# A decoder step's output projections in column halves, the samples' tile second, TensorE fillers in the routing, and expert blocks with one backward stream

**Profiler page.** The page is one execution under the profiler, slowest core; times in us unless marked ns, Lnnn a source line. Parts: engine busy times, 40 slices in busy tenths (PEclk is TensorE's granted clock), DMA queues, the critical chain, the costliest instruction groups (busy, mean ns, idle before and its releaser), DMA issues. The chain is left out here.

```text
span 1137.0 us, 14995 instructions
## 1 busy us (share of the span) xinstructions
PE 1045.4 (92%) x4892; PEld 483.2 (42%) x4892; DVE 603.1 (53%) x1300; ACT 414.2 (36%) x920; POOL 121.9 (11%) x197
## 2 busy tenths in 40 slices
PE   4899989999999998979999999954999999999946
PEld 2464433344555445544444444432433333333312
DVE  2500799999899999676664233353122222222246
ACT  5421853540595533666776011120111111111113
POOL 0302000000000031330000000002011111111042
PEclk9899999999999998899999999975999999999988
DMA  8703516620500041562001122136988583776448
GB/s 336 244 9 96 222 46 255 220 77 0 112 1 1 1 139 34 168 194 47 1 1 38 37 74 75 61 134 232 377 335 339 206 310 129 265 271 243 185 149 345
DMA packets 72565, 170.81 MB, mean 150 GB/s; under 512 B 26567, under 2 KB 43063, under 8 KB 62121
## 3 DMA queue, kind: packets, MB, share of 16 engines
q1 hardware_dynamic: 57996, 122.77, 30.9%
q0 software_dynamic: 14496, 47.12, 11.5%
HBM read 237.18 MB, written 23.91 MB: 230 GB/s over the span
## 5 line engine op out<-in xcount | busy, mean ns | idle before, releaser
L1478 PE MATMUL psum<-mem 128*64 128x512 f32 x768 | 174.4, 608 | 1.6 <-ACT mem L1952 1.1
L1000 PE MATMUL psum<-mem 128*128 128x512 f32 (+1 forms) x384 | 147.8, 541 | 1.4 <-DVE mem L2020 0.8
L1020 PE MATMUL psum<-mem 128*128 128x512 f32 x320 | 140.7, 595 | 0.0
L1390 PE MATMUL psum<-mem 128*128 128x512 f32 x256 | 111.1, 592 | 0.6 <-issue 0.6
L1000 PEld LDWEIGHTS psum<-mem 128*128 128x128 f32 x384 | 71.6, 190 | 69.0 <-issue 58.8
L1478 PEld LDWEIGHTS psum<-mem 128*64 128x64 f32 x768 | 54.2, 140 | 103.8 <-issue 99.7
L1020 PEld LDWEIGHTS psum<-mem 128*128 128x128 f32 x320 | 59.9, 190 | 77.6 <-issue 76.3
L1502 PE MATMUL psum<-mem 128*64 128x512 f32 x384 | 87.6, 598 | 2.4 <-DVE mem L2534 2.4
L2542 DVE TENSOR_TENSOR mem<-psum,mem 128x256 f32<-128x256 f32 x24 | 10.2, 425 | 148.9 <-ACT mem L1960 148.9
L2116 DVE TENSOR_SCALAR_CACHE_REDUCE marks<-mem,top_try_low 128x384 uint16<-128x384 uint16 (+2 forms) x96 | 84.5, 942 | 0.6
L2116 DVE TENSOR_SCALAR_CACHE_REDUCE marks<-mem,top_try 128x384 bf16<-128x384 bf16 (+2 forms) x90 | 79.2, 942 | 0.5
(11 more groups left out here) (398 smaller groups left out, 1369.6 us busy)
## 6 DMA issues: line engine op xcount, KB each, us to landing
mem<-in_w_exp_gate SPq DMA_DIRECT2D x48, 1024.0 KB
mem<-in_w_exp_up SPq DMA_DIRECT2D x48, 1024.0 KB
mem<-in_w_exp_down SPq DMA_DIRECT2D x48, 1024.0 KB
mem<-in_w_ada SPq DMA_DIRECT2D x24, 1024.0 KB, 14.9
y_of_slot<-mem POOLq DMA_DIRECT2D x24, 512.0 KB, 4.0
mem<-in_x_prompt SPq DMA_DIRECT2D x16, 512.0 KB, 5.0
mem<-in_w_in SPq DMA_DIRECT2D x3, 2048.0 KB, 7.6
h_rows<-mem POOLq DMA_DIRECT2D x8, 512.0 KB, 2.9
```

Of the source, the lines that this page charges most:

```text
L1000: mm = pe.matmul(bank[0:rows(i), 0:width], h_t[:, k, cols(i)], w[:, k, 0:width], start=(k == 0), stop=(k == KT - 1))
L1020: mm = pe.matmul(bank[:, 0:n_t], w[:, k, c0:c0 + P], h_t[:, k, t0:t0 + n_t], start=(k == 0), stop=(k == KT - 1))
L1390: mm = pe.matmul(psum[0:r, 2 * (i % 2) + c, :], mix_t[:, k, cols(i)], w_out[:, k, c * 512:(c + 1) * 512], start=(k == 0), stop=(k == KT - 1))
L1478: mm = pe.matmul(psum[half_rows(half), 2 + u, :].rearrange("p (n f) -> p n f", n=2), x_slot_t[:, u, k, half_rows(half)], gate_up_w[2 * u + ...
```

**Timings so far.**

| | before |
|---|---|
| time, median of 3 (lowest to highest) | 1136.13 us (1135.29 to 1140.26) |
| profiled execution: its own time, its span | 1138.7 us, 1137.0 us |
| mean granted TensorE clock | 0.958 of full speed |
| TensorE busy | 1045.4 us, 92% of the span |
| VectorE, ScalarE, GpSimd busy | 603.1, 414.2, 121.9 us |

**Task.**

```python
def layer_forward(x, c, gla_state0, dsa_fn, ...):
    sh_a, sc_a, g_a, sh_m, sc_m, g_m = ada_modulation(c, w_ada, b_ada)
    h = modulate(rms_norm(x, norm1_g), sh_a, sc_a)
    ...
    mix = jnp.concatenate([gla_output(go, gr, gla_norm_g, x.dtype), dsa_fn(dq, dk, dv, iq, ik, iw)], axis=-1)
    x = x + g_a * (mix @ w_out)
    h2 = modulate(rms_norm(x, norm2_g), sh_m, sc_m)
    x = x + g_m * hmoe(h2, w_rg, b_rg, w_re, b_re, w_eg, w_eu, w_ed)
    return x, ...

def hmoe(h, ...):   # 4 groups of 4 experts: best group, then the best 2 experts in it
    ...
    for e in range(N_EXPERTS):          # 16 experts of width 256
        a = jax.nn.silu(h @ w_eg[e]) * (h @ w_eu[e])
        out = out + gates[..., e:e + 1].astype(h.dtype) * (a @ w_ed[e])
    return out
```

**Patch.** The projection of a tile is signalled after each half of 512 columns, and the gate, the addition, the squares, the modulation, the transposes and their copies work on such halves. The product with `gain2` is taken before the norm is known, so that one operation follows the reciprocal. The tiles go in the order 0, samples, 1 to 7. TensorE gets 3, 3 and 4 matmuls whose results nobody reads, after the last logits, after the experts' row, and ahead of the first transposes of the experts. The even steps' second half now walks the blocks backward from the last real one, the odd steps walk 12 to 23 and 24 to 35, and a block number is capped so that padding repeats a real block. So step 0 begins with experts 0 and 15 whatever the routing is, and both are loaded before it is known. The rows of the tail (`gate_m`, `final_g`) are loaded after the last logits, no longer behind the first gather. The slots' row numbers follow the new order of blocks in some more operations on 128x18 values.

```diff
-assert BLOCKS == 4 * STREAM
+assert BLOCKS == 4 * STREAM and NE > STREAM
+FAR = 2 * BLOCKS
-    block_start = BLK * np.array([STREAM * (2 * (j % 2) + half) + j // 2 for half in range(2) for j in range(STEPS)])
+    block_cap = BLK * np.array([(FAR if half else j // 2) if j % 2 == 0 else STREAM * (1 + half) + j // 2 for half in range(2) for j in range(STEPS)])
+    block_shift = -BLK * np.array([1 + j // 2 if j % 2 == 0 and half == 1 else STREAM + 1 for half in range(2) for j in range(STEPS)])
...
+        OUT_ORDER = (0, NT, *range(1, NT))
...
-            for i in range(TILES):
-                if i < 2:
+            for p, i in enumerate(OUT_ORDER):
+                if p < 2:
                     sp.wait_ge(s_qk, len(units))
                 else:
-                    sp.wait_ge(s_x1, i - 1)
-                sp.dma_start(x_again[0:rows(i), i % 2, :], x_dram(i)).then_inc(s_x[i % 2], 16)
+                    sp.wait_ge(s_x1, 2 * (p - 1))
+                sp.dma_start(x_again[0:rows(i), p % 2, :], x_dram(i)).then_inc(s_x[p % 2], 16)
...
-            sp.wait_ge(s_h2_turned, TILES)
-            sp.wait_ge(s_h2, TILES)
+            sp.wait_ge(s_out_projected, 2 * TILES)
+            load_gate_up(0, 1, NE - 1, {})
+            sp.wait_ge(s_h2, 2 * TILES)
             load_gate_up(0, 0, 0, {})
+            load_down(0, 1, NE - 1, {})
             load_down(0, 0, 0, {})
             sp.wait_ge(s_routed, EXPERTS_KNOWN)
...
-            fetch_gate_up(0)
             sp.wait_ge(s_xs[0], 16)
-            for j in range(STEPS):
+            fetch_gate_up(1)
+            fetch_down(1)
+            fetch_gate_up(2)
+            for j in range(2, STEPS):
                 if j + 1 < STEPS:
                     fetch_gate_up(j + 1)
                 fetch_down(j)
...
+            pool.wait_ge(s_logits, TILES)
+            rep_rows(gate_m, 5, s_tailw)
+            pool.dma_start(final_g, a["final_norm_g"].unsqueeze(0).to_broadcast([P, D])).then_inc(s_tailw, 16)
...
-            def out_project(i):
+            def out_project(p, c):
+                i = OUT_ORDER[p]
                 r = rows(i)
-                if i >= 2:
-                    pe.wait_ge(s_x1_summed, i - 1)
-                if i == 1:
+                if p >= 2 and c == 0:
+                    pe.wait_ge(s_x1_summed, p - 1)
+                if i == NT:
                     pe.wait_ge(s_act_steps, OUT_PART_KEPT)
-                for c in range(2):
-                    if i == NT:
-                        mm = pe.matmul(psum[0:r, 2 * (i % 2) + c, :], K("sel4"), out_part[:, c, :], start=True, stop=True)
-                        continue
+                    mm = pe.matmul(psum[0:r, 2 * (p % 2) + c, :], K("sel4"), out_part[:, c, :], start=True, stop=True)
+                else:
                     for k in range(KT):
-                        mm = pe.matmul(psum[0:r, 2 * (i % 2) + c, :], mix_t[:, k, cols(i)], w_out[:, k, c * 512:(c + 1) * 512],
+                        mm = pe.matmul(psum[0:r, 2 * (p % 2) + c, :], mix_t[:, k, cols(i)], w_out[:, k, c * 512:(c + 1) * 512],
                                        start=(k == 0), stop=(k == KT - 1))
                 mm.then_inc(s_out_projected, 1)
 
-            def route(i):
-                r = rows(i)
-                pe.wait_ge(s_h2, i + 1)
-                if i >= 1:
-                    pe.wait_ge(s_h2_t, i)
+            def route(p):
+                r = rows(OUT_ORDER[p])
+                for c in range(2):
+                    pe.wait_ge(s_h2, 2 * p + c + 1)
+                    if p >= 1:
+                        pe.wait_ge(s_h2_t, 2 * p - 1 + c)
+                    for k in range(4 * c, 4 * c + 4):
+                        t = pe.transpose(psum[:, 4 + c, (k % 4) * r:(k % 4 + 1) * r], h2[0:r, p % 2, k * P:(k + 1) * P], ident[0:r, 0:r])
+                    t.then_inc(s_h2_turned, 1)
+
+            def logit_parts(p):
+                r = rows(OUT_ORDER[p])
+                if p >= 2:
+                    pe.wait_ge(s_logit_parts_kept, p - 1)
                 for k in range(KT):
-                    t = pe.transpose(psum[:, 4 + k // 4, (k % 4) * r:(k % 4 + 1) * r], h2[0:r, i % 2, k * P:(k + 1) * P], ident[0:r, 0:r])
-                t.then_inc(s_h2_turned, 1)
-
-            def logit_parts(i):
-                r = rows(i)
-                pe.wait_ge(s_h2_t, i + 1)
-                if i >= 2:
-                    pe.wait_ge(s_logit_parts_kept, i - 1)
-                for k in range(KT):
+                    if k % 4 == 0:
+                        pe.wait_ge(s_h2_t, 2 * p + k // 4 + 1)
                     g = slice(QUAD * (k % 4), QUAD * (k % 4) + QUAD)
-                    mm = pe.matmul(psum[g, 6, (i % 2) * P:(i % 2) * P + r], w_route[:, k, :], h2_t[:, i % 2, k, 0:r], start=(k < 4), stop=(k >= 4))
+                    mm = pe.matmul(psum[g, 6, (p % 2) * P:(p % 2) * P + r], w_route[:, k, :], h2_t[:, p % 2, k, 0:r], start=(k < 4), stop=(k >= 4))
                 mm.then_inc(s_logit_parts, 1)
 
...
-            for i in range(TILES + 2):
-                if i < TILES:
-                    out_project(i)
-                if i >= 3:
-                    logits(i - 3)
-                if i >= 2:
-                    logit_parts(i - 2)
-                if 1 <= i <= TILES:
-                    route(i - 1)
+            def keep_clock(n):
+                for _ in range(n):
+                    pe.matmul(psum[:, 5, :], ident, const[:, 0:512], start=True, stop=True)
+
+            for p in range(2):
+                for c in range(2):
+                    out_project(p, c)
+            out_project(2, 0)
+            route(0)
+            out_project(2, 1)
+            logit_parts(0)
+            route(1)
+            out_project(3, 0)
+            logits(0)
+            logit_parts(1)
+            route(2)
+            out_project(3, 1)
+            logits(1)
+            logit_parts(2)
+            for p in range(4, TILES):
+                out_project(p, 0)
+                logits(p - 2)
+                route(p - 1)
+                out_project(p, 1)
+                logit_parts(p - 1)
+            logits(TILES - 2)
+            route(TILES - 1)
+            logit_parts(TILES - 1)
             logits(TILES - 1)
+            keep_clock(3)
...
             pe.matmul(psum[0:NS, 3, 0:BLOCKS], expert_col[0:BLOCKS, 0:1].to_broadcast([BLOCKS, NS]), ident[0:BLOCKS, 0:BLOCKS],
                       start=True, stop=True).then_inc(s_ranks, 1)
+            keep_clock(3)
...
+            keep_clock(4)
             turn_x(0)
             for j in range(STEPS):
                 gate_up(j)
...
-            def square2(i):
+            def square2(p, c):
+                i = OUT_ORDER[p]
                 r = rows(i)
-                act.wait_ge(s_x1, i + 1)
-                n = own.did(act.activation(h2_sq[0:r, :], x1[0:r, i, :], ACT.Square, accum_out=ss[0:r, i:i + 1]))
-                own.wait(n)
-                act.activation(rstd[0:r, i:i + 1], ss[0:r, i:i + 1], ACT.Sqrt, scale=1.0 / D, bias=K("eps", r)).then_inc(s_rstd2, 1)
-
-            def keep_h2(i):
+                act.wait_ge(s_x1, 2 * p + c + 1)
+                at_c = slice(c * 512, (c + 1) * 512)
+                n = own.did(act.activation(h2_sq[0:r, at_c], x1[0:r, i, at_c], ACT.Square, accum_out=(ss, rstd)[c][0:r, i:i + 1]))
+                if c == 0:
+                    own.wait(n)
+                    own.did(act.activation(ss[0:r, i:i + 1], ss[0:r, i:i + 1], ACT.Identity, scale=1.0 / D, bias=K("eps", r)))
+                    return
+                own.wait()
+                act.activation(rstd[0:r, i:i + 1], rstd[0:r, i:i + 1], ACT.Sqrt, scale=1.0 / D, bias=ss[0:r, i:i + 1]).then_inc(s_rstd2, 1)
...
+            def keep_h2(p):
+                r = rows(OUT_ORDER[p])
+                if p >= 2:
+                    act.wait_ge(s_logit_parts, p - 1)
+                for c in range(2):
+                    act.wait_ge(s_h2_turned, 2 * p + c + 1)
+                    act.activation(h2_t[:, p % 2, 4 * c:4 * c + 4, 0:r], psum[:, 4 + c, 0:4 * r].rearrange("p (k t) -> p k t", k=4), copy).then_inc(s_h2_t, 1)
...
-            def gate_add(i):
+            def gate_add(p):
+                i = OUT_ORDER[p]
                 r, g = rows(i), int(i == NT)
-                dve.wait_ge(s_out_projected, i + 1)
-                n = own.did(dve.tensor_tensor(x1[0:r, i, :].rearrange("p (c d) -> p c d", c=2), psum[0:r, 2 * (i % 2):2 * (i % 2) + 2, :],
-                                              gate_a[0:r, g, :].rearrange("p (c d) -> p c d", c=2), ALU.mult))
-                own.wait(n)
-                dve.sem_inc(s_x1_summed, 1)
-                dve.wait_ge(s_x[i % 2], 16 * (TILES // 3 + i // 2 + 1))
-                dve.tensor_tensor(x1[0:r, i, :], x1[0:r, i, :], x_again[0:r, i % 2, :], ALU.add).then_inc(s_x1, 1)
-
-            def modulate(i):
+                if p >= 2:
+                    dve.wait_ge(s_h2_turned, 2 * (p - 1))
```

(154 more changed lines are left out.)

5 lines of the change are left out of this document (removed).

**Outcome.**

| | before | after |
|---|---|---|
| time, median (lowest to highest) | 1136.54 us (1135.29 to 1140.26, 6 runs) | 1130.76 us (1129.86 to 1133.14, 6 runs) |
| profiled execution: its own time, its span | 1138.7 us, 1137.0 us | 1133.14 us, 1131.5 us |
| mean granted TensorE clock | 0.958 | 0.969 |
| TensorE busy | 1045.4 us, 92% of the span | 1054.8 us, 93% of the span |

A forecast was written before the change was run, and what follows sets the result against it. TensorE bounds the kernel until the last output projection, then the routing chain and the clock until the steady expert steps; -4 + 0.4 - 3.5 - 1.5 = -8.6, so 1127.5 us, range 1119 to 1134.

The forecast's parts named there:

- Column halves: From the last projection's end to the last kept logits: 15.8 us becomes about 8.5, 3.5 moves ahead, net 4 gained.
- Fillers: At the experts' start: first transposes and two gate-ups lose 5.1 us to lowered clock; filler matmuls give back 3.5.
- Less traffic behind the routing: After routing: preloaded experts and earlier late rows save some 1.5 us from gather, slot matmuls and the 0.45 us wait.
- The added routing operations: In the routing chain: two more small VectorE operations give back 0.4 us of the gain.
- The way to slower: In the expert steps: both halves change expert in neighbouring steps; three such steps plus late fillers give about 1142 us.

**Why the prediction was right, and where its sum was wrong.**

The forecast was 1127.5 us (1119 to 1134), a gain of 8.6; the kernel takes 1130.76, a gain of 5.8 in the medians, with 7.2 of gain where the steady expert steps begin. The direction and the place were right. Three of the four terms were mis-sized, and that the sum came as close as it did is partly luck: two terms were put too high and one too low.

The main cause: the second expert step starts when the weights for it have landed, and that is 7.53 us earlier, counted from the start of the output projections. Along the chain that ends there, the index matmuls (they make the row numbers that the first gather needs) start 2.45 us earlier; 0.84 less passes from there to the issue of the gather, since these matmuls run at full clock; the gather takes 2.97 less (4.56 us instead of 7.53); and the 4 MB of weights issued behind it take 1.53 less (14.81 instead of 16.34), with 0.26 lost between the two. So 4.2 of the 7.5 us (2.97 + 1.53 - 0.26) come with less traffic beside the gather and the weights.

Runs with one part taken out agree on the parts, though not on their sum, since each part moves the waits of the others. With the rows of the tail loaded behind the third gather again, as before the change, the steady steps begin 3.75 us later and the kernel takes 1134.59 us, on a chip where the kernel before took 1138.61. Without the column halves and the new order of the tiles, but with all the rest, they begin 3.5 us later and the kernel takes 1134.56 us, on the same chip. Without the fillers, and with the second expert loaded late again, they begin 1.4 and 0.85 us later.

**Column halves: 4 us forecast, 2.5 measured.** The chain from the end of the last projection to the last kept logits was put at 8.5 us and takes 7.8, down from 15.8. But the matmuls that now stand ahead of it, the samples' projection and routing and one tile's routing, were put at 3.5 us and take 5.5 (the end of the last projection moved from 119.5 to 125.0 us). That is the term that was too small; by its own numbers the forecast was 3.8, not 4. The halves alone on the kernel before brought the steady steps forward by 2.6 us.

**Fillers: 3.5 us forecast, 1.4 measured.** The prediction read the slow first transposes (1.97 us) and the slow first gate-up (9.76 us) as time on the path. The fillers did give back 0.8 and 2.7 us there, as forecast. But step 1's weights bound the start of the second gate-up: it waits 2.62 us for them now, and it takes 9.04 us, no less than the 8.73 of before. With all ten fillers taken out the second gate-up did not wait, and the steady steps began 1.4 us later. The weights were issued 1.34 later there: 0.56 with the slower index matmuls (2.81 us instead of 1.98), which do stand ahead of the gather, and 0.78 with a gather of 5.34 us, which no run explains. What TensorE loses while it would have to wait anyway costs nothing.

**Less traffic behind the routing: 1.5 us forecast for all of it, and it is the larger half.** The prediction gave 1.5 us to the gather, the slot matmuls and a wait of 0.45 us for weights together. On the chain it is 4.2 us, and the wait became longer. The rows of the tail are 1152 KB (two of 512 KB and four of 32 KB) on GpSimd's queue. In their old place, beside the 4 MB of step 1 on SP's queue, they stretched the transfer from 14.8 to 18.8 us, so 4.0 us, with the DMA engines 0.98 to 0.99 busy in both. 2 MB of down weights behind those 4 MB on SP's own queue cost 0.6 us (14.8 against 14.2 with them issued later). So in these runs what was issued behind a transfer on its own queue hardly slowed it, and what came from another engine's queue delayed it at once. The Trainium skill (DMA: Bandwidth & Descriptors, section "Queues, rings and completion order") says that each DMA engine takes turns between the queues that have work; by that, a small transfer on another queue delays a large one, and these two runs are in line with it: 4.0 us against 0.6. They don't prove it: the first 512 KB of the rows went out 0.36 us ahead of the weights, so the queue and the order of issue were not told apart. And in the kernel before, with the rows in the same place and 1 MB less behind, the whole transfer took 16.34 us, so the 4.0 hold for the order of the change.

**The preloaded second expert** shortened the first gather, 4.56 us against 6.99 with its 2 MB issued just ahead of it. In the stages this is worth 0.85 us, because the weight wait takes the rest. The median with it loaded late was 3.8 us above the change's, on a chip where the kernel before took 0.8 more; 1.7 us is a last down product at lowered clock in its profile, and the rest was not traced.

**The added routing operations** were put at 0.4 us. From the last kept logits to the index matmuls it is 12.74 us with them and 12.44 without, in two kernels that both have the halves and no fillers, so 0.3.

**The way to slower** was that the backward stream makes both halves change expert in neighbouring steps. It did not come: from the third to the last gate-up it is 254.79 us before and 254.66 after.

What stays open: the halves alone left the time of the kernel before where it was (a ratio of 0.9983 to 1.0018) although they brought the steady steps forward by 2.6 us. A last down product of 5.35 us instead of 3.65 took 1.7 of that back in the one profile there is; whether it does so in all its runs was not measured. And of the 7.2 us at the steady steps the medians show 5.8. From the third gate-up to the end the eight profiles differ by 3.5 us (319.7 to 323.2), so one profile of each kernel can't tell how much of a gain at the steady steps reaches the end.

**What to carry to other kernels.**

Before a clock loss or a slow first step is priced, look at what the next step waits for: if it is a transfer, the gain ahead of it is turned into a wait. At such a start look for small transfers on another engine's queue that run beside the large one that is waited for, and move them to where the DMA engines are idle. And when work is reordered so that a chain gets shorter, price also what now stands ahead of the chain, row by row.

**What the runs showed of the hardware.**

The clock fell without an idle engine: without the fillers 72 matmuls of 24 columns (the same line of the kernel as the index matmuls) ran from 788.8 to 793.2 us with TensorE busy throughout at clock 1.00, and the second gate-up, which followed without a wait, had a clock of 0.51 in its first 1.8 us (the lower of the two levels, 1.2 GHz) and 0.81 over the whole, and took 8.77 us instead of 7.09. The windows of that kernel:

```profile
788.80:793.20 4.40, 4.40 (x76) 4.21 (x75) 0.00 (x0) 1.24 (x2) 0.94 (x1) 1.00 1.02 431
793.20:795.00 1.80, 1.80 (x7) 0.57 (x8) 0.00 (x0) 0.38 (x1) 0.00 (x0) 0.51 0.97 391
793.20:802.00 8.80, 8.80 (x34) 2.64 (x34) 0.00 (x0) 0.38 (x1) 0.00 (x0) 0.81 0.45 184
```

It took no wait for weights to lower it. In all eight profiles the second gate-up comes behind these 72 matmuls and takes 8.4 to 9.3 us, with waits from none to 6.43 us ahead of it. And with the late rows in their old place, where the wait is the longest, the clock had fallen while TensorE was still busy with the end of those matmuls and the transposes behind them, before the wait began at 791.3 us:

```profile
790.00:791.00 1.00, 1.00 (x16) 0.86 (x15) 0.00 (x0) 0.21 (x1) 0.00 (x0) 0.85 1.07 438
791.00:791.40 0.40, 0.33 (x2) 0.00 (x0) 0.00 (x0) 0.04 (x1) 0.00 (x0) 0.50 0.90 358
```

What in that stretch made it fall no run shows: none had the second gate-up without the 72 matmuls ahead of it.

And behind the same wait of 2.36 to 2.37 us the last down product took 3.65 us in six profiles (clock 1.00 where it was read, in two of them) and 5.35 in two (0.68 in both).
